# Closing of a mixture-of-experts trunk: residual added by TensorE, last rows weighted per slot, expert rows stored three loads sooner

## The diff under test

Stores of expert rows are issued after load 10, 13, ... instead of 13, 16, ... . The residual is no longer added by VectorE: TensorE multiplies it by the identity into the PSUM banks that then take the last expert's rows. The weight of the last expert is brought from tokens to slots by four matmuls of one column and applied by ScalarE and VectorE as they split the rows. ScalarE scales the first gathered row of each token; VectorE adds the second. VectorE's low half of the last rows comes ahead of its add. The branch for experts with over 128 tokens uses other banks.

```diff
@@ SyncE
-                    if m >= 13 and (m - 13) % 3 == 0:
+                    if m >= 10 and (m - 10) % 3 == 0:
                         store(stored)
                         stored += 1
@@ TensorE
                 last.then_inc(S["place_T"], 1)
+                for i in range(TT):
+                    last = nc.tensor.matmul(SLOT_WEIGHT, picks[0][:, i, :], last_weight[:, i, :], start=(i == 0), stop=(i == TT - 1))
+                last.then_inc(S["slot_mm"], 1)
+
+                def residual(half, i):
+                    nc.tensor.matmul(BACK[half][i][:, :], ident[:, :], x2_tok[:, i, half * 512:half * 512 + 512], start=True, stop=False)
+
+                residual(0, 0)
                 most = most_of(pe)
...
+                pe.wait_ge(S["slot_ok"], 1)
+                residual(1, 1)
                 pe.wait_ge(S["y_ok"], 2 * LAST)
                 for half in range(2):
+                    if half == 1:
+                        residual(0, 1)
+                        residual(0, 2)
                     for f in range(FT):
...
+                residual(0, 3)
                 for half in range(2):
                     pe.wait_ge(S["last_lo_ok"], half + 1)
+                    if half == 1:
+                        residual(1, 0)
                     for i in range(TT):
-                        nc.tensor.matmul(BACK[half][i][:, :], place_of_last[:, i, :], last_hi[:, half * 512:half * 512 + 512], start=True, stop=False)
+                        if half == 1 and i == 2:
+                            residual(1, 2)
+                            residual(1, 3)
+                        nc.tensor.matmul(BACK[half][i][:, :], place_of_last[:, i, :], last_hi[:, half * 512:half * 512 + 512], start=False, stop=False)
@@ ScalarE
+                def scale_row(i):
+                    act.wait_ge(picked_in[i], 32)
+                    nc.scalar.activation(picked[i][:, 0, :], picked[i][:, 0, :], ACT.Copy, scale=weight[:, i, 0:1]).then_inc(S["scaled_y"], 1)
+
                 for half in range(2):
                     act.wait_ge(S["last_mm"], half + 1)
-                    nc.scalar.activation(last_hi[:, half * 512:half * 512 + 512], Y[half][:, :], ACT.Copy).then_inc(S["last_hi_ok"], 1)
+                    if half == 0:
+                        act.wait_ge(S["slot_ok"], 1)
+                    nc.scalar.activation(last_hi[:, half * 512:half * 512 + 512], Y[half][:, :], ACT.Copy, scale=slot_weight).then_inc(S["last_hi_ok"], 1)
+                    scale_row(half)
+                scale_row(2)
+                scale_row(3)
@@ VectorE
+                dve.wait_ge(S["slot_mm"], 1)
+                nc.vector.tensor_copy(slot_weight, SLOT_WEIGHT).then_inc(S["slot_ok"], 1)
...
                 def add(i):
-                    dve.wait_ge(picked_in[i], 32)
-                    nc.vector.scalar_tensor_tensor(out=picked[i][:, 0, :], in0=picked[i][:, 0, :], scalar=weight[:, i, 0:1], in1=x2_tok[:, i, :],
-                                                   op0=ALU.mult, op1=ALU.add).then_inc(S["added"], 1)
-                    dve.wait_ge(S["added"], 2 * i + 1)
+                    dve.wait_ge(S["scaled_y"], i + 1)
...
-                    nc.vector.tensor_tensor(last_lo[:, cols], Y[half][:, :], last_hi[:, cols].bitcast(F32), ALU.subtract).then_inc(S["last_lo_ok"], 1)
+                    nc.vector.scalar_tensor_tensor(out=last_lo[:, cols], in0=Y[half][:, :], scalar=slot_weight, in1=last_hi[:, cols].bitcast(F32),
+                                                   op0=ALU.mult, op1=ALU.subtract).then_inc(S["last_lo_ok"], 1)
...
-                    nc.vector.scalar_tensor_tensor(out=picked[i][:, 0, cols], in0=BACK[half][i][:, :], scalar=last_weight[:, i, :], in1=picked[i][:, 0, cols],
-                                                   op0=ALU.mult, op1=ALU.add).then_inc(S["total_ok"], 1)
+                    nc.vector.tensor_tensor(picked[i][:, 0, cols], picked[i][:, 0, cols], BACK[half][i][:, :], ALU.add).then_inc(S["total_ok"], 1)
...
+                last_low(0)
                 add(0)
-                last_low(0)
+                last_low(1)
                 add(1)
-                last_low(1)
                 add(2)
                 add(3)
```

More of the change, by code:

```diff
@@ L1646, in build_trunk @@
                      "chosen_ok before_ok total_ok0 x0_mm place_mm total_mm picks_ok first_mm first_ok entry_ok zeroed scattered no_row most_ok rows_ok "
-                     "place_T place_T_ok last_mm last_hi_ok last_lo_ok back_mm gf_in added total_ok last_sq std_ok last_rstd res_ok out_ok").split()
+                     "place_T place_T_ok last_mm last_hi_ok last_lo_ok back_mm gf_in scaled_y slot_mm slot_ok x2_mm added total_ok last_sq std_ok last_rstd res_ok out_ok").split()
             S = {n: a.sem(n) for n in names}
@@ L1656, in build_trunk @@
             BACK = [[bank[0], bank[1], bank[2], bank[3]], [bank[4], bank[7], bank[5], bank[6]]]
+            SLOT_WEIGHT = bank[7][:, 0:1]
+            slot_weight = mx[:, 0, :]
             picked_in = [a.sem(f"picked_in{i}") for i in range(TT)]
@@ L1670, in build_trunk @@
             more_T = [XG[0], XG[1]]
+            MORE_GATE, MORE_UP = Y
             block = s.enter_context(nc.Block())
@@ L1757, in _ @@
                     pool.wait_ge(R["y_out"], 16 * NE * MORE)
-                    pool.wait_ge(S["added"], 2 * TT)
+                    pool.wait_ge(S["added"], TT)
                     for i in range(TT):
@@ L1878, in _ @@
                 with pe.If(most > SLOTS):
+                    pe.wait_ge(S["last_lo_ok"], 2)
                     with pe.Fori(0, NE) as e:
@@ L1887, in _ @@
                             pe.wait_ge(R["xT_ok"], m)
-                            for out_, wt, done in ((GATE, wg1, R["gate_mm"]), (UP, wu1, R["up_mm"])):
+                            for out_, wt, done in ((MORE_GATE, wg1, R["gate_mm"]), (MORE_UP, wu1, R["up_mm"])):
                                 for k in range(KT):
@@ L1893, in _ @@
                             for f in range(FT):
-                                last = nc.tensor.transpose(HID[:, f * P:(f + 1) * P], hid[:, f * P:(f + 1) * P], ident[:, :])
+                                last = nc.tensor.transpose(more_T[0][:, f * P:(f + 1) * P], hid[:, f * P:(f + 1) * P], ident[:, :])
                             last.then_inc(R["hid_T"], 1)
@@ L1989, in _ @@
                             act.wait_ge(R["gate_mm"], m)
-                            nc.scalar.activation(silu[:, :], GATE[:, :], ACT.Silu).then_inc(R["silu_ok"], 1)
+                            nc.scalar.activation(silu[:, :], MORE_GATE[:, :], ACT.Silu).then_inc(R["silu_ok"], 1)
                             act.wait_ge(R["hid_T"], m)
-                            nc.scalar.activation(hT1, HID[:, :].rearrange("p (f s) -> p f s", f=FT), ACT.Copy).then_inc(R["hT_ok"], 1)
+                            nc.scalar.activation(hT1, more_T[0][:, :].rearrange("p (f s) -> p f s", f=FT), ACT.Copy).then_inc(R["hT_ok"], 1)
                 nc.scalar.preload_act_table_set("sqrt_and_others")
@@ L2206, in _ @@
                             dve.wait_ge(R["up_mm"], m)
-                            nc.vector.tensor_tensor(hid[:, :], silu[:, :], UP[:, :], ALU.mult).then_inc(R["hid_ok"], 1)
+                            nc.vector.tensor_tensor(hid[:, :], silu[:, :], MORE_UP[:, :], ALU.mult).then_inc(R["hid_ok"], 1)
                             dve.wait_ge(R["down_mm"], m)
@@ L2216, in _ @@
                             dve.wait_ge(R["over_added"], 2 * i + n + 1)
-                dve.wait_ge(S["added"], 2 * TT)
+                dve.wait_ge(S["added"], TT)
                 for i in range(TT):
```

## The computation

```python
for e in range(N_EXPERTS):
    he = jax.nn.silu(n @ wg[e]) * (n @ wu[e])
    out = out + combine[:, e:e + 1] * (he @ wd[e])
...
x = x + hier_moe(hn, ...)
return rms_norm(x, norm_f)
```

## Baseline

| | us |
|---|---|
| median of 3 runs | 1230.78 |
| lowest, highest | 1227.55, 1230.79 |
| the profiled execution: own time | 1227.32 |
| the profiled execution: span | 1225.4 |
| TensorE busy in the span | 1147.1 (94%) |
| VectorE busy | 777.9 (63%) |
| ScalarE busy | 606.6 (50%) |

### Profiler output for the unedited kernel

One profiled execution on the slowest core, in us unless ns is written; L12 is line 12 of the kernel. 1 busy time (PEld: TensorE's weight loads), 2 busy tenths in 40 slices (PEclk: granted clock), 3 DMA queues, 4 the chain that ended last, 5 costly groups with the idle time before them and its releaser, 6 DMA issues. The chain is left out here.

```text
span 1225.4 us, 19445 instructions
## 1 busy us (share of the span) xinstructions
PE 1147.1 (94%) x7902; PEld 914.4 (75%) x7902; DVE 777.9 (63%) x1185; ACT 606.6 (50%) x915; POOL 75.7 (6%) x135
## 2 busy tenths in 40 slices
PE   6999999999879999998999999999699999999983
PEld 6987777777767777776777888768578877888862
DVE  2126576665766765565775554433558899988867
ACT  5237666661213333333543332234547878878852
POOL 1000000000012111111000000000030000000011
PEclk9999999999989999999999999999799999999996
DMA  9473566467964445563835522300389999999964
GB/s 290 139 238 110 159 197 186 152 214 211 230 169 102 127 127 144 144 164 99 321 130 179 158 87 86 120 18 2 146 267 396 397 400 398 397 401 397 401 247 187
DMA packets 239900, 255.28 MB, mean 208 GB/s; under 512 B 52359, under 2 KB 178465, under 8 KB 237953
## 3 DMA queue, kind: packets, MB, share of 16 engines
q1 hardware_dynamic: 233044, 235.08, 57.7%
q0 software_dynamic: 5760, 14.17, 3.4%
q10 hardware_dynamic: 1005, 4.76, 1.6%
HBM read 212.52 MB, written 41.46 MB: 207 GB/s over the span
## 5 line engine op out<-in xcount | busy, mean ns | idle before, releaser
L240 PE MATMUL bank<-xn_hi,w_hi 128*128 128x512 f32 (+1 forms) x664 | 278.5, 419 | 4.2 <-DVE conv_y L964 3.4
L242 PE MATMUL bank<-xn_hi,w_lo 128*128 128x512 f32 (+1 forms) x664 | 261.8, 394 | 0.0
L241 PE MATMUL bank<-xn_lo,w_hi 128*128 128x512 f32 (+1 forms) x664 | 260.8, 393 | 0.0
L235 DVE TENSOR_TENSOR w_lo<-raw,w_hi 128x1024 fp32r<-128x1024 f32 x106 | 129.7, 1224 | 156.5 <-ACT w_hi L223 156.0
L223 ACT ACTIVATE w_hi<-raw 128x1024 fp32r<-128x1024 f32 x106 | 111.3, 1052 | 107.4 <-PE bank L242 97.6
L240 PEld LDWEIGHTS bank<-xn_hi,w_hi 128*128 128x128 f32 (+1 forms) x664 | 125.1, 188 | 40.4 <-issue 6.7
L241 PEld LDWEIGHTS bank<-xn_lo,w_hi 128*128 128x128 f32 (+1 forms) x664 | 125.3, 189 | 30.4 <-issue 5.7
L242 PEld LDWEIGHTS bank<-xn_hi,w_lo 128*128 128x128 f32 (+1 forms) x664 | 125.2, 189 | 28.7
L1162 DVE TENSOR_TENSOR xn_lo<-piece,xn_hi 128x1024 fp32r<-128x1024 f32 x76 | 88.8, 1217 | 6.1 <-ACT xn_hi L1157 6.1
L1157 ACT ACTIVATE xn_hi<-piece 128x1024 fp32r<-128x1024 f32 x76 | 77.0, 1067 | 21.8 <-PE bank L1777 11.3
L1775 PE MATMUL bank<-xn_hi,x_hi 128*128 128x512 f32 x188 | 76.3, 406 | 5.2 <-DVE xn_lo L1162 5.2
(11 more groups left out here) (370 smaller groups left out, 1961.1 us busy)
## 6 DMA issues: line engine op xcount, KB each, us to landing
raw<-in_w_in SPq DMA_DIRECT2D x66, 512.0 KB, 4.0
piece<-in_w_e_up SPq DMA_DIRECT2D x11, 2048.0 KB, 20.5
piece<-in_w_e_gate SPq DMA_DIRECT2D x9, 2048.0 KB, 18.0
piece<-in_w_e_down SPq DMA_DIRECT2D x9, 2048.0 KB, 20.7
rkv<-in_w_e_gate SPq DMA_DIRECT2D x7, 2048.0 KB, 18.0
rkv<-in_w_e_down SPq DMA_DIRECT2D x7, 2048.0 KB, 20.7
rkv<-in_w_e_up SPq DMA_DIRECT2D x5, 2048.0 KB, 21.8
raw<-in_wkv_mem SPq DMA_DIRECT2D x16, 512.0 KB, 4.3
```

The costliest lines, as they stand in the source:

```text
L235: ops.tensor_tensor(w_lo[:, u % RING, :, 0:wide], raw[:, n % RAWS, :, 0:wide], w_hi[:, u % RING, :, 0:wide].bitcast(F32), ALU.subtract).th ...
L240: nc.tensor.matmul(out[0:wide, :], w_hi[:, n, k, 0:wide], hi[:, k, :], start=first, stop=False)
L241: nc.tensor.matmul(out[0:wide, :], w_hi[:, n, k, 0:wide], lo[:, k, :], start=False, stop=False)
L242: return nc.tensor.matmul(out[0:wide, :], w_lo[:, n, k, 0:wide], hi[:, k, :], start=False, stop=end)
```

## A guess before measuring

Bounds: loads filling DMA with TensorE busy nearly throughout until about 1183 us, then VectorE's adds. Shift of 3.0 (-3.1, -1.2, +1.3) plus 1.5 from a shorter chain gives -4.5: 1226.3 us, range 1222.0 to 1231.0.

## Measured

Run time stayed within half a per cent, down by 0.38%.

The changed kernel takes 1226.41 us (median of 8 runs, 1224.77 to 1227.67) beside 1231.15 us for the kernel before on the same chip: ratio 0.9962, 95% interval 0.995 to 0.9974, so 4.7 us (3.2 to 6.2) faster. Timed once more in a later set it took 1224.0 us beside 1231.24 us, ratio 0.9945 (0.9927 to 0.9963).

A forecast was written before the change was run, and what follows sets the result against it.

The forecast's parts named there:

- a shift of 3.0 us by the earlier stores: Last down projection but one and the gathers come 3.0 us sooner, from terms of -3.1, -1.2 and +1.3.
- The wait for the old store: ScalarE's copy of an expert's rows: its 6.84 us wait goes, and with it TensorE's 3.08 us standing; -3.1 us.
- The half clock behind the gap: TensorE behind that gap: eight matmuls at 0.63 us instead of 0.40; most of that comes back, -1.2 us.
- The extra store ahead of every load: Load queue: one more 512 KB store ahead of every later load, where TensorE already waited 1.5 us; +1.3 us.
- The closing, 1.5 us shorter: Tail: one of VectorE's two 1.28 us adds per token tile goes to ScalarE, shortening the chain by 1.5 us.
- a scaling and an add behind it end at about 1205.8, where 1210.3 stood: Tail: last gather lands at 1203.3 instead of 1206.3; work behind it ends 4.5 us sooner, shift included.
- TensorE's residuals have slack: Closing: residuals about 0.85 us each put the last rows about 4.4 us back, still just inside the gathers' landing.

## Afterwards

### Why the prediction was right in its time, and wrong in how it was made up

The time: 1226.3 us was forecast and 1226.41 measured. The forecast was a sum of a shift of 3.0 us by the earlier stores and 1.5 us by a shorter closing. The runs show that the stores carry the gain, 6.2 and 5.9 us by the medians when they were moved alone, and that the closing adds nothing that can be measured. The stores were put too low and the closing too high, the two errors cancelled, and that the time was hit so closely is luck.

**The wait for the old store: right.** The forecast was that ScalarE's copy of expert 13's rows, 6.84 us late because the store before last of the same buffer hadn't landed, would stop waiting, and TensorE's gap of 3.08 us with it. In the changed kernel the copy waits for no store, TensorE's gap is 0.19 us, and with the stores late again and the rest of the change kept it is 2.80 us. That is the main cause of the outcome: with the closing changed and the stores late the kernel took 1231.44 us, the same as before (1231.34 us); with the stores early and the closing old it took 1225.09 and 1225.33 us. From the transposing of expert 14's hidden rows (the last expert but one) to the last transposes ahead of the closing, the two traces with late stores took 19.29 and 17.48 us, and all six with early stores 14.86 to 14.88. How a store gets that late is seen in the timeline of the kernel before: it was issued at 1154.62, behind 2 MB loads that kept the DMA engines at about 400 GB/s, and landed at 1173.61. With early stores the store of the same rows was issued 10 to 13 us sooner, counted from the routing. The Trainium skill (DMA: Bandwidth & Descriptors, Queues, rings and completion order) states that an SDMA engine takes the descriptors of a ring in ring order; the trace agrees, a 512 KB store taking 19 us behind loads and 2.6 us, the last of them, when no load stood before it.

**The half clock behind the gap, 1.2 us: only partly borne out.** The kernel before had eight matmuls near 0.63 us behind its gap, at a granted clock of 0.52. They followed one another every 0.43 us instead of 0.23, which cost about 1.5 us and not 1.2: the stretch took 1.8 us more than that of the other trace with late stores (19.29 against 17.48), and 0.3 of that is its longer gap. But with late stores and a gap of 2.80 us the granted clock stayed full, so this part of the gain was not sure: at this place it came in one of two traces with the gap and in none of the six without it.

**The extra store ahead of every load, +1.3 us: not seen.** The 1.5 us gap of TensorE near 985 us had been read as a load that came late and that one more store would delay further. At that place the two traces with late stores have 1.48 us each; of the six with early stores four have 0.7 to 1.1 us and two have none. So the gap didn't grow. From the routing to expert 14 traces with late stores took 290.67 and 293.61 us, with early ones 289.84 to 292.20, on the mean 1.3 us less (290.8 against 292.1), within that scatter. The DMA engines are as full as before, 398 GB/s from 950 to 1160 us in both, but a term for the extra bytes doesn't show. With this term gone and 2.6 to 4.4 us gained behind expert 14's transposes, the stores bring more than the 3.0 forecast; two traces with late stores are too few to say how much of the rest of their 5.9 to 6.2 us belongs to the middle of the expert stage.

**The closing, 1.5 us shorter: wrong.** The step that failed is "a scaling and an add behind it end at about 1205.8, where 1210.3 stood". Two things are wrong in it. First, the last gather was taken to land near 1206.3 in the kernel before, 15.9 us behind the last transposes, and to move with them. No engine waited for it there, so its landing stands in no wait, but the DMA view has it: issued at 1200.35, it landed 6.7 us later, at about 1207.0, 16.6 us behind the transposes. In the changed kernel it was issued 9.5 us behind them (9.9 before), took 7.35 us and landed after 16.9 us. The last gather in the DMA view of the kernel before (us to landing at the end):

```profile
rkv<-y_scr,rows_i POOLq DMA_INDIRECT x1, 6.7
```

The same in the changed kernel:

```profile
rkv<-y_scr,rows_i POOLq DMA_INDIRECT x1, 7.4
```

Behind the landing come 1.15 us of scaling and 1.28 us of add, and the adds end 19.4 us behind the transposes. Second, the 1210.3 it was compared with, 19.9 us behind the transposes, held a wait of 0.96 us for the second pair of gathers. Without that wait VectorE's old chain of eight adds and two low halves ends after 19.0 us, as the trace with the stores alone moved shows. So nothing was left to win: the closing took 34.03 and 33.79 us with the change, and 34.02 and 33.81 us without it. Four VectorE operations of 1.28 us were taken away and nothing came of it, since the gathers' arrival and the scaling behind it took their place as the bound. With the scaling left out the closing took 32.15 us.

**TensorE's residuals have slack: right.** A residual of 512 columns in full precision was put at 0.85 us, four times what a full-precision matmul of 128 columns had taken, and the last rows 4.4 us back on TensorE. Two residuals took 1.88 us and the last product's second half came 3.9 us later. With all eight left out the closing took 34.11 us instead of 34.03, and the kernel 1225.6 us. The slack isn't wide: with the scaling left out instead, which shortened the closing by 1.9 us, the residuals were on the chain that ended last. The Trainium skill (FP8 and Floating Point Precision, TensorE Precision Notes) puts true FP32 at four passes through the array; the trace agrees, 0.94 us for one residual against the 0.23 us at which the reduced-precision products of 512 columns follow one another.

### What to carry to other kernels

When a result goes out from one of two buffers beside a stream of bulk loads, look at the store's place in the queue and not only at its size (19 us behind loads here, 2.6 without): issue it ahead of as many bulk loads as its data allows. Nine copies waited for stores in the kernel before, and the longest of these waits is the one that led to TensorE's longest gap there. Before work is taken off a busy engine in a closing, put down when the last input lands and what must follow it; if that is already as long as the engine's own chain, the move is worth nothing. Take the landing from the DMA view, as an input that nobody waited for shows in no wait; and take the waits out of the old chain before comparing with it. Two traces with the same span may hide a gain of 5 us when one of them was quick in code that wasn't changed, so measure both from a common instruction; and a sum that hits the time says nothing of its terms until each is run alone.

### What the runs showed of the hardware

- A gap of 2.80 us on TensorE left the granted clock at full (1.00), one of 3.08 us at the same place in the kernel before stood ahead of 0.52 from 1178.8 to 1182.3. The length of one gap alone doesn't tell which comes: elsewhere in the traces, gaps of 2.83 us (stores alone, second trace) and 3.03 us (scaling left out) early in the expert stage, of 2.40 us in the closing with the stores alone, and of 2.07 us near 909 us in the kernel before also stood ahead of matmuls at 0.63 us.
- A gather of 128 rows of 4 KB was issued every 1.24 us by GpSimd once under way. In the kernel before the eight landed 5.1 to 7.2 us behind their issue, in the changed one 4.4 to 7.35, the longest being the eighth's.
- The last gather landed 7.1 to 7.6 us behind its issue in the four traces in which ScalarE scales the gathered rows, and 6.3 to 6.7 us in the four in which it doesn't, among them the changed kernel with only the scaling left out (6.7). How the scaling would hold a gather up, no run tells.
